# A two-layer decoder trunk on eight cores: layer 1 as one stage, with attention, projections and MLP of neighbouring blocks interleaved

**Trace summary.** The page is one execution under the profiler, slowest core; times in us unless marked ns, Lnnn a source line. Parts: engine busy times, 40 slices in busy tenths (PEclk is TensorE's granted clock), DMA queues, the critical chain, the costliest instruction groups (busy, mean ns, idle before and its releaser), DMA issues. The chain is left out here.

```text
span 4464.7 us, 62272 instructions; the slowest of 8 cores (4434.0 to 4464.7 us)
## 1 busy us (share of the span) xinstructions
PE 3848.7 (86%) x16960; PEld 1675.4 (38%) x16960; DVE 1534.5 (34%) x1851; ACT 2225.4 (50%) x4174; POOL 656.8 (15%) x1244
## 2 busy tenths in 40 slices
PE   4579999999999688885788778778878799999999
PEld 1234434444444233332333333333333344444444
DVE  2344443443443133332333333333333222222221
ACT  3444353362452166665778778878874022222221
POOL 3131121221320134341111100110100000000000
PEclk8789999999999899998889889889989899999999
DMA  9988659669544533322110110110104755555553
GB/s 153 168 189 210 166 183 219 150 200 205 173 156 167 183 91 101 101 68 71 48 39 23 47 39 25 38 49 24 36 24 136 260 185 187 187 187 187 189 170 132
DMA packets 146448, 576.40 MB, mean 129 GB/s; under 512 B 15664, under 2 KB 16432, under 8 KB 103856
## 3 DMA queue, kind: packets, MB, share of 16 engines
q1 hardware_dynamic: 90096, 434.75, 30.9%
q0 software_dynamic: 26656, 78.96, 11.1%
q10 hardware_dynamic: 29376, 58.72, 3.9%
HBM read 539.64 MB, written 129.79 MB: 150 GB/s over the span
## 5 line engine op out<-in xcount | busy, mean ns | idle before, releaser
L1043 ACT ACTIVATE c_pT<-c_pss 128x512 bf16<-128x512 f32 (+3 forms) x2304 | 1086.2, 669 | 263.1 <-PE c_pss L1086 241.3
L1101 PE MATMUL c_pso<-c_pT,c_Vp 128*128 128x512 bf16 (+3 forms) x2304 | 877.5, 384 | 258.8 <-DVE c_oT L1069 206.3
L581 PE MATMUL c_psf<-c_h,c_ring 128*128 128x512 bf16 x4096 | 912.7, 381 | 19.5 <-ACT c_rt L345 12.0
L594 PE MATMUL c_psf<-c_aT,c_ring 128*128 128x512 bf16 x4096 | 919.9, 382 | 0.0
L1086 PE MATMUL c_pss<-c_QT,c_KT 70*128 70x512 bf16 (+3 forms) x2304 | 867.0, 382 | 34.9 <-DMA c_KT<-Ks 34.9
L345 ACT ACTIVATE c_rt<-c_psf 128x512 bf16<-128x512 f32 x512 | 303.5, 598 | 661.1 <-PE c_psf L581 500.2
L581 PEld LDWEIGHTS c_psf<-c_h,c_ring 128*128 128x128 bf16 x4096 | 401.0, 98 | 513.6 <-issue 40.0
L594 PEld LDWEIGHTS c_psf<-c_aT,c_ring 128*128 128x128 bf16 x4096 | 403.2, 98 | 489.5 <-issue 13.8
L1067 DVE RECIPROCAL c_rr<-c_pso 1x512 f32<-1x512 f32 x128 | 428.7, 3349 | 291.2 <-PE c_pso L1101 289.7
L1101 PEld LDWEIGHTS c_pso<-c_pT,c_Vp 128*128 128x128 bf16 x2304 | 233.5, 101 | 716.6 <-issue 602.3
L77 ACT ACTIVATE c_n_sq<-c_xt 128x512 bf16<-128x512 f32 x256 | 154.9, 624 | 612.8 <-PE c_n_stat L86 400.6
(11 more groups left out here) (100 smaller groups left out, 2649.0 us busy)
## 6 DMA issues: line engine op xcount, KB each, us to landing
c_ring<-w1s SPq DMA_DIRECT2D x128, 1024.0 KB, 6.7
c_ring<-w2s SPq DMA_DIRECT2D x128, 1024.0 KB, 5.0
c_xt<-x SPq DMA_DIRECT2D x20, 2048.0 KB, 13.8
c_ring<-wis SPq DMA_DIRECT2D x32, 1024.0 KB, 14.8
c_xt<-x ACTq DMA_DIRECT2D x12, 2048.0 KB, 12.5
w1s<-mlp_w POOLq DMA_DIRECT2D x16, 1024.0 KB, 90.2
w2s<-mlp_w POOLq DMA_DIRECT2D x16, 1024.0 KB, 140.4
c_ring<-wos SPq DMA_DIRECT2D x16, 1024.0 KB, 5.0
```

The source lines that it names most:

```text
L581: ins = pe.matmul(psf[i % 3][:, :], lhsT=wt[:, o0:o0 + 128], rhs=h2[:, kc, :], start=(kc == 0), stop=(kc == 7))
L594: ins = pe.matmul(psf[i % 3][:, :], lhsT=wt[:, fc * 128:(fc + 1) * 128], rhs=aT[:, fc, :], start=(fc == 0), stop=(fc == 31))
L1043: act.activation(out=pT[n % NBUF][:, c0:T], in_=pss[n % NBUF][:, c0:T], func=AF.Exp).then_inc(expd, 1)
L1101: pe.matmul(pso[gi % 2][:, c0:T], lhsT=Vp[(h // 2) % 2][:, kt, v0:v0 + 128], rhs=pT[n % NBUF][:, c0:T], start=(kt == 0), stop=(kt == 4 * q ...
```

**Old kernel.**

| | us |
|---|---|
| median of 3 runs | 4676.12 (4473.93, 4676.12, 4685.25) |
| the profiled execution's own time | 4466.23 |
| its span, slowest of 8 cores | 4464.7 |
| fastest core | 4434.0 |

**Task.**

```python
for layer in range(DEPTH):                      # layer 0: RG-LRU mixer, layer 1: attention
    h = rms_norm(x, mix_norm[layer])
    mixed = rglru_mixer(h, ...) if layer == 0 else fox_mixer(h, ...)
    x = x + mixed
    x = x + sq_relu_mlp(rms_norm(x, mlp_norm[layer]), mlp_w1[layer], mlp_w2[layer])

def fox_mixer(h, w_in, b_f, q_gain, k_gain, w_out):     # 16 heads of 64, 4096 positions
    q, k, v, f_logit = jnp.split(h @ w_in, [D_MODEL, 2 * D_MODEL, 3 * D_MODEL], axis=-1)
    q, k = rms_norm(heads(q), q_gain), rms_norm(heads(k), k_gain)
    c = cumsum(log_sigmoid(f_logit + b_f))              # per head, over positions
    s = (q @ k.T) * 64 ** -0.5 + c[t] - c[s]            # causal: s <= t, else -1e30
    return (softmax(s) @ v) @ w_out

def sq_relu_mlp(h, w1, w2):
    return jnp.square(jax.nn.relu(h @ w1)) @ w2
```

**Modification.** Layer 1 becomes one stage, `fox_phase`. For i from -1 to 8 it runs the attention of block i (512 queries, its keys up to that block, eight pairs of heads one after the other), and between the attention's steps it puts the slots of other work: the projections of block i+1, and the output product and the MLP of block i-1. One step handles one tile of 128 keys for both heads of a pair: two score products, the slots that fall to the step, then the two value products of the step before. 98 slots (46 for the first blocks) are spread evenly over the 32(i+1) steps of a block.

Key tiles before the query block no longer carry the forget sums in the product: their scores are products over 64 rows, one head on rows 0 to 63 and the other on rows 64 to 127, the key's part of the forget sum is a bias of the exponential, and the query's part is a row multiplied on after these tiles (`scale_pair`). The four tiles on the diagonal still use 70 rows. The accumulators are copied out as a pair (`take_pair`), the denominators of a pair are inverted as a 128x8 tile, and the spreading and the multiplication come some steps later. The score banks are 4 (two steps) where they were 6, the accumulators 2, and 2 more banks serve all the other products. The squared relu runs on VectorE (it was ScalarE and VectorE), and the keys, values and weights are loaded again for each block from the stores in HBM. The stream between attention and MLP is no longer stored.

```diff
+VSLOT = {24: 0, 25: 1, 26: 2, 28: 3, 29: 4, 30: 5, 31: 6, 32: 7}
+NORM_LAG = (5, 12, 13, 20, 24, 28, 32, 40)
+ROW_LAG = (1, 2, 2, 2, 2, 2, 2, 2)
+RECIP_LAG = (2, 5, 5, 5, 5, 5, 5, 5)
+BCAST_LAG = (3, 8, 8, 8, 8, 8, 8, 8)
+def fox_phase(nc, src, dst, wq, wo, w1, w2, wf, par, b_f, Qp, Kp, Vs, Ca, Ws, Cr, Rs, Rr):
...
+    T = 512
     NB = S // T
-    NW = 3 * D + NH
+    RINGW = 4
+    NOFF = 4
+    NP = 6
...
+    steps = [(i, p, kt) for i in range(NB) for p in range(8) for kt in range(4 * (i + 1))]
...
+    def slots(i):
+        lo = 0 if i <= NB - 1 else 16
+        return range(lo, 98 if i >= 1 else 46)
+    def ticks(i):
+        ss = slots(i)
+        n = 32 * (i + 1) if 0 <= i < NB else 0
+        if n == 0:
+            return [(None, [s]) for s in ss]
+        return [(base(i) + a, ss[a * len(ss) // n:(a + 1) * len(ss) // n]) for a in range(n)]
...
+        st = [[sc.sb("st%d%d" % (n, h), [128, T], F32) for h in range(2)] for n in range(3)]
+        rbc = [sc.sb("rbc%d" % n, [128, T], F32) for n in range(2)]
...
+        pT = [sc.sb("pT%d" % n, [128, T], BF16) for n in range(NP)]
...
+        pss = [sc.ps("pss%d" % n, [128, T]) for n in range(4)]
+        pso = [sc.ps("pso%d" % n, [128, T]) for n in range(2)]
+        psf = [sc.ps("psf%d" % n, [128, T]) for n in range(2)]
...
+                def load_off(c):
+                    if c < len(offs):
+                        i, p, j = offs[c]
+                        sp.dma_start(out=ko[c % NOFF][:], in_=Kp[p, :, j * T:(j + 1) * T]).then_inc(off_in[c % NOFF], 16)
+                        sp.dma_start(out=vo[c % NOFF][:], in_=Vs[p, :, 4 * j:4 * j + 4, :]
+                                     ).then_inc(off_in[c % NOFF], 16)
...
+                def load_pair(q):
+                    if q >= 64:
+                        return
+                    i, p = divmod(q, 8)
+                    cols = slice(i * T, (i + 1) * T)
+                    if p == 0:
+                        wait_stored(i)
+                    sem = pair_in[q % 2]
+                    sp.dma_start(out=qo[q % 2][:], in_=Qp[p, :, cols]).then_inc(sem, 16)
+                    sp.dma_start(out=kd[q % 2][0:64, :, :],
+                                 in_=Kp[p, :, cols].rearrange("(h d) t -> d h t", h=2)).then_inc(sem, 16)
+                    sp.dma_start(out=kd[q % 2][64:67, :, :],
+                                 in_=Ca[2 * p:2 * p + 2, :, cols].rearrange("h r t -> r h t")).then_inc(sem, 16)
+                    sp.dma_start(out=qd[q % 2][0:64, :, :],
+                                 in_=Qp[p, :, cols].rearrange("(h d) t -> d h t", h=2)).then_inc(sem, 16)
+                    sp.dma_start(out=qd[q % 2][67:70, :, :],
+                                 in_=Ca[2 * p:2 * p + 2, :, cols].rearrange("h r t -> r h t")).then_inc(sem, 16)
+                    sp.dma_start(out=vd[q % 2][:], in_=Vs[p, :, 4 * i:4 * i + 4, :]).then_inc(sem, 16)
...
+                def exponent(n):
+                    i, p, kt = steps[n]
+                    off = kt < 4 * i
+                    c0 = 0 if off else (kt - 4 * i) * 128
+                    for h in range(2):
+                        act.wait_ge(s_mm, 2 * n + h + 1)
+                        if h == 0 and n >= 3:
+                            act.wait_ge(o_mm, n - 2)
+                        if off and p == 0 and kt == 0 and h == 0:
+                            act.wait_ge(bias_ok, i)
+                        k = (2 * n + h) % NP
+                        if off:
+                            act.activation(out=pT[k][:], in_=pss[(2 * n + h) % 4][:, :], func=AF.Exp,
+                                           bias=bi[i % 2][:, kt, 2 * p + h:2 * p + h + 1]).then_inc(expd, 1)
+                        else:
+                            act.activation(out=pT[k][:, c0:T], in_=pss[(2 * n + h) % 4][:, c0:T],
+                                           func=AF.Exp).then_inc(expd, 1)
...
+                def scale_pair(q):
+                    i = q // 8
+                    dve.wait_ge(o_mm, last_step(q) - 3)
+                    dve.wait_ge(wt_in, 16 * (q - 7))
+                    if q >= 3:
+                        dve.wait_ge(o_ok, 2 * (q - 2))
+                    for h in range(2):
+                        dve.tensor_tensor(out=st[q % 3][h][:], in0=pso[h][:, :], in1=wt[:, h * T:(h + 1) * T], op=ALU.mult
+                                          ).then_inc(scaled, 1)
+                def take_pair(q):
+                    dve.wait_ge(o_mm, last_step(q) + 1)
+                    if q < 8:
+                        if q >= 3:
+                            dve.wait_ge(o_ok, 2 * (q - 2))
+                        for h in range(2):
+                            dve.tensor_copy(out=st[q % 3][h][:], in_=pso[h][:, :]).then_inc(taken, 1)
+                    else:
+                        dve.wait_ge(scaled, 2 * (q - 7))
+                        for h in range(2):
+                            dve.tensor_tensor(out=st[q % 3][h][:], in0=pso[h][:, :], in1=st[q % 3][h][:], op=ALU.add
+                                              ).then_inc(taken, 1)
+                def invert(q):
+                    dve.wait_ge(rl_in, 16 * (q + 1))
+                    dve.reciprocal(out=rl[:], in_=rl[:]).then_inc(recip, 1)
+                def normalize(q):
+                    i, p = divmod(q, 8)
+                    dve.wait_ge(rbc_in[q % 2], 32 * (q // 2 + 1))
+                    if p == 0 and i:
+                        psf_wait(dve, "out", i - 1, 7)
+                    for h in range(2):
+                        rows = slice(64 * h, 64 * h + 64)
+                        dve.tensor_tensor(out=oT[rows, p, :], in0=st[q % 3][h][rows, :], in1=rbc[q % 2][rows, :],
+                                          op=ALU.mult).then_inc(o_ok, 1)
...
+                def mask(n):
+                    i, p, kt = steps[n]
+                    jd = kt - 4 * i
+                    for h in range(2):
+                        t = pT[(2 * n + h) % NP]
+                        pool.wait_ge(expd, 2 * n + h + 1)
+                        pool.affine_select(out=t[:, jd * 128:jd * 128 + 128], in_=t[:, jd * 128:jd * 128 + 128],
+                                           pattern=[[1, 128]], compare_op=ALU.is_ge, fill=0.0, base=0,
+                                           channel_multiplier=-1).then_inc(masked, 1)
+                def store_rows(q):
+                    pool.wait_ge(taken, 2 * q + 2)
+                    pool.dma_start(out=Rs[q:q + 1, 0:T], in_=st[q % 3][0][64:65, :]).then_inc(row_out, 16)
+                    pool.dma_start(out=Rs[q:q + 1, T:2 * T], in_=st[q % 3][1][0:1, :]).then_inc(row_out, 16)
+                def load_rows(q):
+                    pool.wait_ge(row_out, 32 * (q + 1))
+                    if q:
+                        pool.wait_ge(rr_out, 16 * q)
+                    pool.dma_start(out=rl[:], in_=Rs[q, :].rearrange("(p j) -> p j", j=8)).then_inc(rl_in, 16)
+                def store_recip(q):
+                    pool.wait_ge(recip, q + 1)
+                    pool.dma_start(out=Rr[q, :].rearrange("(p j) -> p j", j=8), in_=rl[:]).then_inc(rr_out, 16)
+                def spread(q):
+                    pool.wait_ge(rr_out, 16 * (q + 1))
+                    if q >= 2:
+                        pool.wait_ge(o_ok, 2 * (q - 1))
+                    for h in range(2):
+                        pool.dma_start(out=rbc[q % 2][64 * h:64 * h + 64, :],
+                                       in_=Rr[q:q + 1, h * T:(h + 1) * T].partition_broadcast(64)
+                                       ).then_inc(rbc_in[q % 2], 16)
...
+                def scores(n):
+                    i, p, kt = steps[n]
+                    q = 8 * i + p
+                    if n >= 2:
+                        pe.wait_ge(expd, 2 * n - 2)
+                    if kt == 0:
+                        pe.wait_ge(pair_in[q % 2], 96 * (q // 2 + 1))
+                    if kt < 4 * i:
+                        c = off_chunk(i, p, kt // 4)
+                        if kt % 4 == 0:
+                            pe.wait_ge(off_in[c % NOFF], 32 * (c // NOFF + 1))
+                        k0 = (kt % 4) * 128
+                        for h in range(2):
+                            rows = slice(64 * h, 64 * h + 64)
+                            pe.matmul(pss[(2 * n + h) % 4][:, :], lhsT=ko[c % NOFF][rows, k0:k0 + 128],
+                                      rhs=qo[q % 2][rows, :], start=True, stop=True).then_inc(s_mm, 1)
+                    else:
+                        c0 = (kt - 4 * i) * 128
+                        for h in range(2):
+                            pe.matmul(pss[(2 * n + h) % 4][:, c0:T], lhsT=kd[q % 2][:, h, c0:c0 + 128],
+                                      rhs=qd[q % 2][:, h, c0:T], start=True, stop=True).then_inc(s_mm, 1)
+                def values(n):
+                    i, p, kt = steps[n]
+                    q = 8 * i + p
+                    off = kt < 4 * i
+                    jd = kt - 4 * i
```

(210 more changed lines are left out.)

885 lines of the change are left out of this document (507 added, 378 removed).

**Estimate beforehand.** With the reciprocal wait off the accumulators and ScalarE-limited steps filled, TensorE's products set the length: blocks 2400, start 100, end 140, less 80, plus 70, is 2630 us, 4140 in all; side-by-side products and clock bring 4110, range 3940 to 4330.

**Effect.** Run time went down by 5.3%.

The changed kernel takes 4234.95 us (median of 4 runs, 4234.02 to 4503.05) against 4575.02 us before (4471.44 to 4685.25). The medians mix executions in which one die shows a lower clock with executions without; without the former the ratio is 0.9468 (95% interval 0.944 to 0.9495), 5.3% faster, 4234 us against 4472.

A forecast was written before the change was run, and what follows sets the result against it.

The forecast's parts named there:

- this wait: Layer 1's attention, middle 800 us: 159 us idle ahead of the value products, 128 for the multiplication awaiting spread reciprocals.
- filling steps that ScalarE would limit: Layer 1's attention: a two-head step has 0.87 us of products against 0.93 us for two exponentials; other work fills it.
- ScalarE's exponential at 0.463 us: Attention steps: one exponential taken as 7.87/17 = 0.463 us, two per step as 0.93 us.
- such a step at 1.1 us: Merged attention: a step without a slot put at 1.1 us, with only one step of lead in the score banks.
- Start and first projection: Layer 1's beginning, before block 0: adds 100 us to the sum over blocks.
- Block 0: First block of the merged stage: about 80 us of the 2400 us summed over blocks 0 to 7.
- The last block's output product and MLP, with the tail: End of layer 1: the last MLP with its tail adds 140 us.
- Blocks 1 to 7: Merged stage: about 235, 260, 300, 330, 375, 410 and 410 us, one block after the other.
- short diagonal tiles: Diagonal of the attention blocks: shorter tiles take 80 us off the sum.
- A step of two heads with a slot: Merged attention: four products and a slot of eight, 0.87 + 1.74 = 2.6 us.
- The allowance for side-by-side products: Paired 64-row score products: 896 steps lose up to 0.2 us each, 180 us, counted in part.
- The rival: Merged stage: clock stays 0.88, 360 us more, uncovered hand-overs and masks 200 more, ending at 4700 us; slower by over 2%: 0.06.

**Why the direction was right and the gain too large.**

The forecast was 4110 us, faster; measured were 4235 us, inside the range of 3940 to 4330, at a ratio of 0.9468 to the kernel before. Of the 356 us that the forecast took off (4466 - 4110), 238 came (4472 - 4234).

**The main cause of the gain is that the accumulators come free at once.** Before, the value products of a group of key tiles waited for a 3.35 us reciprocal, two transfers and a multiplication on the accumulator two groups back: 206 of the 259 us that TensorE stood idle ahead of them. With nothing but a copy out of the accumulators, and every stage left as it was, the kernel of before reached 0.9516 of its time (0.949 to 0.9541), against 0.9468 (0.944 to 0.9495) for the whole change. That alone is about nine tenths of the gain. The attention stage fell from 1352 to 1133 us, 168 us of it idle time and 52 us busy time, at a clock of 0.98 instead of 0.89. In the changed kernel TensorE waits some 50 us for its accumulators. The forecast named this wait first and was right in that. The converse, the merged stage with its accumulators held as before, was not run.

**That interleaving would bring a gain of its own, by filling steps that ScalarE would limit, was the step in which the forecast was wrong in kind.** It took ScalarE's exponential at 0.463 us, as in the kernel before (from a row in which three of 17 tiles are shorter; full tiles came every 0.48 us). The change gives the exponentials ahead of the diagonal a bias from a tile, and with it two took 1.26 us where two without took 1.08 us in the same run; one after the other they came every 0.58 us (10.51/18). Run without other work between, a step of two heads takes 1.16 us against 0.87 us for its four products, and the changed kernel with its other work in two bunches took 4766 us. The forecast had put such a step at 1.1 us for the short lead of its score banks, which is how far scores are computed ahead of the exponential: the size was near, the reason was not the one that the trace shows. Spread slots hide this loss, but it is one that the merger itself brought.

The comparison that matters is with separate stages whose accumulators are copied out. The time from the last product of layer 0 to the end is, on the mean of eight cores, 2950 us before, 2730 with the copies and 2742 in the changed kernel (2751 when it was run again). On their slowest cores TensorE is busy 2470 us and idle 265 with the copies, and busy 2433 and idle 311 in the merged stage: the merger removed idle time at the seams of the projection, the output product and the MLP (127, 17 and 30 us before) and put 150 us at its own ends. So layer 1 itself shows no gain from the merger. What the changed kernel has over the copies comes ahead of layer 1: layer 0 ends at 1483 and 1488 us on the mean of the cores in the two profiled executions of the changed kernel, where it ends at 1501 us before and 1502 us with the copies. TensorE's wait for weights of layer 0 between 500 and 1100 us on core 5, before and after:

```profile
PE c_psg L610 <- DMA c_ring<-wis: 14.7, 4, 5.0
PE c_psg L610 <- DMA c_ring<-wis: 7.1, 4, 3.9
```

The code of layer 0 is the same; the weights of layer 1, which are converted meanwhile, are stored in other pieces. That this is the cause was not isolated. The merged stage with full 128-row score products agrees: its ratio of 0.9449 (0.9421 to 0.9476) lies clear below that with the copies, its layer 1 takes 2731 us and its layer 0 ends at 1479 us, on the mean of cores 0 to 3.

**The sum missed in three terms.** Start and first projection were put at 100 us and took 130: TensorE waits 15 us until the constants that GpSimd writes and the first squares of the norm are there (on three of the eight cores the squares come last), and 17 us for the first pair's load, which can't start before the last store of the projection. Block 0 was put at 80 us and took 133. GpSimd issues the row transfers and waits for them in order, and the masks stand behind them; with block 0's division left out the masks' wait fell from 33.5 to 7.9 us and the block to 116 us, 9 us of which are a wait for the keys and values of the next block. The last block's output product and MLP, with the tail, were put at 140 us and took 165, 21 us of it the wait for the last pair's reciprocals, with nothing left to cover it. These are 107 us. Blocks 1 to 7 were forecast at 2310 us by the same sum (2320 less 80 for short diagonal tiles, 70 added for waits) and took 2317; the agreement is one of the sum, as block 1 took 17 us more than its 235 and block 5 14 us less than its 375. A step of two heads with a slot, eight products of other work, was put at 2.6 us and measured 2.59. The stage also began 19 us earlier than on the core the forecast was read from, for the most part the earlier end of layer 0 told above. 4140 + 107 + 7 - 19 is 4235.

**The allowance for side-by-side products was mis-sized.** The forecast took 30 us off on balance, from a possible 180, and the runs show nothing to take off. The products over rows 0 to 63 and 64 to 127 do run together, 0.32 us for the two, but the value products before them take 0.54 us instead of 0.44. With full 128-row products in their place the ratio was 0.9449 (0.9421 to 0.9476), no worse. The Trainium skill, "TensorEngine Tiling (Array Packing)", section Key Properties, states both sides: tiles run matmuls in parallel, and changing the tiling mode drains the engine. The trace agrees with both, with 0.1 us at each entry.

**The rival** that a clock of 0.88 would hold didn't occur: blocks 2 to 7 ran at 0.97 to 0.99. Low clocks (0.76 before block 0, 0.80 in it, 0.90 behind block 7) stand where TensorE idles.

**What to carry to other kernels.**

When a row of the profile shows an engine waiting for the tail of a long chain (reciprocal, transfers, multiplication), first copy the buffer out and see what is left; here some twenty lines gave nine tenths of what a new stage of 900 lines gave. Before merging stages, count what the merger changes in the parts, here the bias that each exponential now reads, and write its start, first block and tail as terms of their own, as nothing covers them. One pair of narrow products side by side between full ones paid nothing here; whether several pairs in a row would was not run.

**What the hardware showed beyond expectation.**

- Two products over disjoint halves of the rows start together and take 0.32 us where two full ones take 0.43, and the product pair ahead of them grows by 0.10 us.
- Removing short stops, by the copies alone, raised the granted clock of the attention stage from 0.89 to 0.98 and took 52 us off its 1093 busy, a gain on top of the stops.
- Two exponentials of 128x512 tiles that begin on an idle ScalarE took 1.08 us without and 1.26 us with a bias that is read from a tile, 0.09 us for each.
